# Prompt attention: reciprocal of the softmax sum applied to the weighted values instead of the probabilities

### What is the reference?

```python
def block(args):            # one block of 128 queries
    qb, start = args
    s = jnp.einsum('bqhd,bkhd->bhqk', qb, k) * scale
    q_pos = start + jnp.arange(Q_BLOCK, dtype=jnp.int32)
    s = jnp.where(key_pos[None, :] <= q_pos[:, None], s, -jnp.inf)
    p = jax.nn.softmax(s, axis=-1)
    ctx = jnp.einsum('bhqk,bkc->bqhc', p, ckv_f)
    return jnp.einsum('bqhc,chv->bqhv', ctx, w_uv_f)
```

### What was edited?

The probabilities are left unscaled. `norm` still inverts the row sums, and now copies the reciprocal of a head into 64 columns of a tile `spread` (128 queries by 2 heads x 64 columns). `mix` first transposes `spread` on TensorE into the second 128 columns of the output bank, so that the reciprocals lie as the weighted values do: value columns of the two heads on the partitions, queries on the columns. ScalarE copies the weighted values to `mixT` as before, and VectorE then multiplies them there by the transposed reciprocals (`scale_out`), in the order of its program before `norm` of an even item. `turn` waits for the exponentials alone. The output bank is free, and the pair's rows are ready to be stored, when `scale_out` is done.

```diff
--- before.py
+++ after.py
@@ -1404,11 +1404,12 @@
         pT = c.at("pT", [P, 2, 2, SEQ], F32, at + 4 * 4 * 512)
         at += 4 * 4 * 512 + 4 * 4 * SEQ
         nmax, total, inv = (c.at(n, [P, 4], F32, at + 32 * k) for k, n in enumerate(("nmax", "total", "inv")))
+        spread = c.at("spread", [P, 4, 2 * DV], F32, at + 96)
         T, S, O = banks[:, 0:2, :], banks[:, 2:6, :].rearrange("p b n -> p (b n)"), banks[:, 6:8, :]
-        scored, masked, maxed, exped, normed = (c.sem(n) for n in ("scored", "masked", "maxed", "exped", "normed"))
+        scored, masked, maxed, exped = (c.sem(n) for n in ("scored", "masked", "maxed", "exped"))
         inverted = c.sem("inverted")
         turned, kept = c.sem("turned"), c.sem("kept")
-        mixed, out_kept = c.sem("mixed"), c.sem("out_kept")
+        mixed, out_copied, out_kept = c.sem("mixed"), c.sem("out_copied"), c.sem("out_kept")
         mirror_step, norm_guessed, arm_made, arm_guessed, mirror_made = (
             c.sem("mirror_step"), c.sem("norm_guessed"), c.sem("arm_made"), c.sem("arm_guessed"), c.sem("mirror_made"))
         reflect_step, reflected = c.sem("reflect_step"), c.sem("reflected")
@@ -1440,7 +1441,7 @@
         REFLECT_AT = (8, 10, 12, 14)
         AFTER = {20: ("w", 0), 22: ("w", 1), 24: ("w", 2), 26: ("w", 3), 38: ("q", 0),
                  42: ("a", 0), 43: ("a", 1), 44: ("a", 2), 45: ("a", 3)}
-        units, first_unit, end_unit, normed_at, number = [], [], [], [], {}
+        units, first_unit, end_unit, number = [], [], [], {}
         for n, (hp, i, e) in enumerate(items):
             first_unit.append(len(units))
             units += [(n, a, min(4, i + 1 - a)) for a in range(0, i + 1, 4)]
@@ -1448,8 +1449,6 @@
             if n in AFTER:
                 number[AFTER[n]] = len(units)
                 units.append(AFTER[n])
-        for u in units:
-            normed_at.append((normed_at[-1] if normed_at else 0) + (len(u) == 3))
         MIXED = 4
 
         def score(pe, n):
@@ -1480,11 +1479,11 @@
             dve.wait_ge(exped, n + 1)
             b = slice(n % 4, n % 4 + 1)
             nc.vector.reciprocal(inv[:, b], total[:, b]).then_inc(inverted, 1)
-            dve.wait_ge(inverted, n + 1)
-            for u in range(first_unit[n], end_unit[n]):
-                _, a, m = units[u]
-                p = probs[:, span(n, a * P, (a + m) * P)]
-                nc.vector.tensor_scalar(p, p, inv[:, b], None, ALU.mult).then_inc(normed, 1)
+            dve.wait_ge(inverted, 2 * n + 1)
+            if n >= 8:
+                dve.wait_ge(mixed, n // 2 - 3)
+            nc.vector.tensor_copy(spread[:, (n // 2) % 4, (n % 2) * DV:(n % 2 + 1) * DV],
+                                  inv[:, b].to_broadcast([P, DV])).then_inc(inverted, 1)
 
         def exp(act, n):
             _, i, _ = items[n]
@@ -1599,7 +1598,7 @@
             def turn(n):
                 for u in range(first_unit[n], end_unit[n]):
                     _, a, m = units[u]
-                    pe.wait_ge(normed, normed_at[u])
+                    pe.wait_ge(exped, n + 1)
                     if u >= 2:
                         pe.wait_ge(kept, u - 1)
                     for j in range(m):
@@ -1613,6 +1612,8 @@
                 pe.wait_ge(kept, end_unit[2 * s + 1])
                 if s >= 2:
                     pe.wait_ge(out_kept, s - 1)
+                pe.wait_ge(inverted, 2 * (2 * s + 2))
+                nc.tensor.transpose(O[:, s % 2, P:2 * P], spread[:, s % 4, :], keep.ident[:])
                 for k in range(i + 1):
                     for e in range(2):
                         h = 2 * hp + e
@@ -1643,6 +1644,13 @@
         def vector(dve):
             step = self.dve_steps = Steps(dve, reflect_step)
 
+            def scale_out(s):
+
+                hp, i, _ = items[2 * s]
+                rows = keep.mixT[:, 4 + hp, i * P:(i + 1) * P]
+                dve.wait_ge(out_copied, s + 1)
+                nc.vector.tensor_tensor(rows, rows, O[:, s % 2, P:2 * P], ALU.mult).then_inc(out_kept, 1)
+
             def reflect(part):
                 q = keep.q_s[:, :, 0:DN]
                 big, none, ge = (keep.mirror[:, n, :] for n in (BIG, NONE, SIGN))
@@ -1663,9 +1671,13 @@
             for n in range(2, len(items)):
                 if n + 1 < len(items):
                     peak(dve, n + 1)
+                if n % 2 == 0 and n > MIXED:
+                    scale_out((n - 1 - MIXED) // 2)
                 norm(dve, n)
                 if n in REFLECT_AT:
                     reflect(REFLECT_AT.index(n))
+            for s in range((len(items) - 1 - MIXED) // 2, len(items) // 2):
+                scale_out(s)
 
         def scalar(act):
             def keep_p(n):
@@ -1680,7 +1692,7 @@
                 hp, i, _ = items[2 * s]
                 act.wait_ge(mixed, s + 1)
                 nc.scalar.activation(keep.mixT[:, 4 + hp, i * P:(i + 1) * P], O[:, s % 2, 0:P], ACT.Copy)\
-                  .then_inc(out_kept, 1)
+                  .then_inc(out_copied, 1)
 
             def guess_norm():
```

### What does the profiler show before the change?

How to read it: one execution, slowest core, us unless ns; L and a number is a source line. 1 busy time by engine, 2 the same in 40 slices (tenths; PEclk the granted TensorE clock), 3 DMA queues, 4 the chain that set the end, 5 groups by cost and what they waited for, 6 DMA issues and landing times.

```text
span 2152.1 us, 34019 instructions
## 1 busy us (share of the span) xinstructions
PE 2118.8 (98%) x12617; PEld 1777.7 (83%) x12617; DVE 1516.9 (70%) x2364; ACT 969.4 (45%) x2276; POOL 697.6 (32%) x769
## 2 busy tenths in 40 slices
PE   8999998999999999999999999999999999999999
PEld 6988666878787878787878778899999999987776
DVE  4447766888788888888878776677676676754345
ACT  5447665556565656565656553311111211233334
POOL 1754102575656656565657441000000000000000
PEclk9999999999999999999999999999999999999999
DMA  5200102260504031313223133411111111054353
GB/s 186 63 17 6 68 17 74 71 215 9 176 9 157 28 138 47 123 62 108 77 100 107 45 113 108 143 49 39 49 49 49 39 49 49 20 188 156 130 185 128
DMA packets 96675, 185.30 MB, mean 86 GB/s; under 512 B 9512, under 2 KB 65664, under 8 KB 88175
## 3 DMA queue, kind: packets, MB, share of 16 engines
q1 hardware_dynamic: 81085, 99.68, 14.1%
q0 software_dynamic: 15456, 83.88, 11.4%
HBM read 169.49 MB, written 14.36 MB: 85 GB/s over the span
## 4 chain that ended last, share of the span: by engine, by line
PE 93%; DVE 4%; ACT 1%; issue 1%; DMA 0%; another core or an unknown queue 0%; SPq 0%; ACTq 0%; DVEq 0%
PE in_banks L2173 32%; PE in_banks L2868 23%; PE in_banks L3178 11%; PE in_banks L2149 5%; PE in_banks L506 5%; PE in_banks L2244 4%; PE in_banks L2185 3%; PE in_banks L1462 2%; PE in_banks L1619 1%; PE in_banks L1606 1%; PE in_banks L927 1%; PE in_banks L937 1%; PE in_banks L971 1%; PE in_banks L3151 1%; DVE ca_cells L2700 0%
## 5 line engine op out<-in xcount | busy, mean ns | idle before, releaser
L2456 ACT ACTIVATE in_banks<-in_banks 128x512 f32<-128x512 f32 x512 | 298.2, 582 | 324.1 <-PE in_banks L2173 309.6
L2173 PE MATMUL in_banks<-cache_w_hi,ca_hi 128*128 128x512 f32 x1024 | 427.8, 418 | 5.5 <-DVE ca_lo L2546 4.9
L2700 DVE TENSOR_REDUCE ca_cells<-in_banks 128x8 f32<-128x512 f32 x512 | 351.9, 687 | 88.1 <-ACT in_banks L2456 72.0
L2173 PE MATMUL in_banks<-cache_w_lo,ca_hi 128*128 128x512 f32 x1024 | 403.0, 394 | 0.0
L2173 PE MATMUL in_banks<-cache_w_hi,ca_lo 128*128 128x512 f32 x1024 | 401.5, 392 | 0.0
L2173 PEld LDWEIGHTS in_banks<-cache_w_hi,ca_lo 128*128 128x128 f32 x1024 | 193.1, 189 | 46.6
L2173 PEld LDWEIGHTS in_banks<-cache_w_hi,ca_hi 128*128 128x128 f32 x1024 | 193.1, 189 | 44.0 <-DVE ca_lo L2546 10.1
L2037 POOL TENSOR_TENSOR ca_product<-cache_kpe,attn_q_row_odd 128x512 f32<-128x512 f32 x128 | 164.8, 1291 | 174.3 <-DVE ca_cells L2705 172.9
L2173 PEld LDWEIGHTS in_banks<-cache_w_lo,ca_hi 128*128 128x128 f32 x1024 | 193.7, 189 | 32.3
L2546 DVE TENSOR_TENSOR ca_lo<-in_banks,ca_hi 128x512 fp32r<-128x512 f32 x256 | 174.8, 683 | 59.9 <-ACT ca_hi L2353 58.5
L2037 POOL TENSOR_TENSOR ca_product<-cache_kpe,ca_q_row_even 128x512 f32<-128x512 f32 x128 | 164.7, 1294 | 140.2 <-DVE ca_cells L2705 136.1
(11 more groups left out here) (466 smaller groups left out, 4251.0 us busy)
## 6 DMA issues: line engine op xcount, KB each, us to landing
ca_down_raw<-in_w_down SPq DMA_DIRECT2D x44, 512.0 KB, 3.3
keep_w_uv<-in_w_gate SPq DMA_DIRECT2D x22, 512.0 KB, 3.9
ca_up_raw<-in_w_up SPq DMA_DIRECT2D x22, 512.0 KB, 3.7
keep_ctx<-in_w_down SPq DMA_DIRECT2D x22, 512.0 KB, 3.8
late_room<-in_x_prompt SPq DMA_DIRECT2D x8, 512.0 KB, 4.1
ca_m<-mixed_scratch SPq DMA_DIRECT2D x8, 512.0 KB, 4.0
ca_x<-in_x_prompt SPq DMA_DIRECT2D x8, 512.0 KB, 3.8
ca_w_raw<-in_w_o SPq DMA_DIRECT2D x16, 256.0 KB, 2.8
```

The source lines that it names most:

```text
L2173: last = nc.tensor.matmul(KK[:, t, :], x[:, n % 2, t, ck, :], w[:, par, ck, :], start=(m == 0), stop=(m == 5))
L2456: nc.scalar.activation(SQ[:, t, :], KK[:, t, :], ACT.Square).then_inc(squared, 1)
L2700: nc.vector.tensor_reduce(ss[:, par, 2 * n + t, :], SQ[:, t, :].rearrange("p (h d) -> p h d", d=DN), AX.X, ALU.add).then_inc(summed, 1)
```

### How fast was the old version?

| what | value |
|---|---|
| time, median of 3 | 2154.11 us (2154.0 to 2154.41) |
| the profiled execution: own time, span | 2154.16 us, 2152.1 us |
| TensorE busy in the span | 2118.8 us (98%) |
| VectorE | 1516.9 us (70%) |
| ScalarE | 969.4 us (45%) |
| GpSimd | 697.6 us (32%) |
| chain of waits, share of TensorE | 93% |
| prompt attention | about 213 to 370 us of the span |

### Did it help?

New time over old: 1.0075, so slower.

The changed kernel takes 2170.03 us (median of 4, 2169.82 to 2171.23) against 2154.26 us (median of 4, 2154.0 to 2155.32): a ratio of 1.0075, with a 95% interval of 1.0063 to 1.0087. It is slower by 15.8 us. The profiled execution took 2170.24 us with a span of 2168.2 us, 16.1 us more than before.

The account below looks back on a forecast made before the run. In the prompt attention TensorE was taken as the limit where probability blocks are wide, VectorE from 215 to 240 us. Terms -5 - 4 + 3.5 gave about -5 us, so 2149 us, range 2142 to 2157.

Parts of the forecast that it names:

- scaling of the probabilities left out: Prompt attention: removing VectorE's 96 scalings takes 5 us off the path, plus 3 to 4 us in wide blocks.
- 64 copies of the reciprocals: VectorE, prompt attention: some 0.2 us each, 13 us of work; in narrow blocks about what the scaling cost, nothing won.
- 32 transposes on TensorE: Prompt attention: 0.11 us each, 3.6 us, nearly all counting where TensorE is full, less where it waits.
- 32 products, their work alone: VectorE, prompt attention: 32 products of 128 columns at about 0.29 us, 9 us of work, with no term in the sum.
- the way to the other side: VectorE's product waits for ScalarE's copy, delaying the next maximum 0.3 us in 32 pairs: 10 us back, about 2159 us.
- VectorE would be relieved: Prompt attention: about 42 us of scalings removed, 13 us of copies and 9 us of products added; some 20 us lighter.
- turning a block would no longer wait for the scaling: Transposes' weight loads sat idle 13.9 us for the scalings; needing only exponentials, the path loses 5 us.
- the 3 to 4 us on top: Prompt attention, wide blocks: further gain where VectorE's throughput holds up the row maxima.

### Why was the prediction wrong?

Forecast were 2149 us, 5 us faster; measured were 2170.03 us, 15.8 us slower. The main cause is a new wait: VectorE multiplies an output only after ScalarE has copied it, and in VectorE's program that product stands before the next reciprocal and the next row maximum. With the same 32 products in the same places, but on tiles that need no copy by ScalarE, the kernel took 2159.34 us, 5.9 us above before; so the wait, with the later freeing of the output bank that comes of it, costs 9.9 us of the 15.8. With the whole change kept and only ScalarE's copies of the outputs and VectorE's products placed elsewhere, it took 2160.5 us, 7.0 us above before. TensorE's clock doesn't explain it: at the same mean clock of 0.997 the changed kernel took 2169.8 to 2171.2 us, the one without the wait 2159.1 to 2160.9 us. Point by point, in the order in which the parts were added:

| part | forecast | measured | from |
|---|---|---|---|
| scaling of the probabilities left out | -9 us | -5.3 us | 2153.46 to 2148.14 us |
| 64 copies of the reciprocals | about 0 | +2.2 us | -5.3 to -3.1 us beside before |
| 32 transposes on TensorE | +3.5 us | +8.5 us | -3.1 to +5.4 us |
| 32 products, their work alone | 0 | +0.5 us | +5.4 to +5.9 us |
| the products' wait for ScalarE | 0 in the sum, +10 us as the way to the other side | +9.9 us | +5.9 to +15.8 us |
| sum | -5 us | +15.8 us | |

Each time beside before is uncertain by 2 to 3 us either way, so the copies and the work of the products can't be told from each other or from nothing; the other three lines can. The kernel with the copies alone was timed on another chip than the others, each beside the kernel before there; on one and the same chip copies and transposes together cost 10.8 us (2148.14 to 2158.9 us).

- That VectorE would be relieved was right in direction: its busy time fell by 16.0 us (1516.9 to 1500.9), where 20 us were forecast. But busy time wasn't what the path needed.
- That turning a block would no longer wait for the scaling was right: 13.9 us of waiting weight loads went, and 3.5 us for the exponentials came. The gain was mis-sized, 5.3 us in place of 9: the 3 to 4 us on top, for maxima held up by VectorE's throughput, can't be found in it.
- The transposes were mis-sized: 0.11 us each, the weight load's busy time per transpose in runs of transposes, was taken for a transpose that stands alone between matmuls of another kind. Two of them lengthened the stretch of two weighted sums by 0.53 us, 0.27 us each, and 32 cost 8.5 us (7.2 us between executions of equal mean clock). With 0.27 us the forecast would have been about no change.
- The step that failed worst is the one that left the product's wait out of the sum and kept it as the strongest way to the other side. Its mechanism and its price were named as they came out (0.3 us in each of 32 pairs, 10 us), but it wasn't followed through the program. Following it shows that it had to come: at every odd item ScalarE copies an output only after it has copied the transposed probabilities of that item, while VectorE, in the step of the even item behind it, has taken its maximum and comes to the product at once. In the trace VectorE waited 32.7 us in 28 waits there, up to 3.5 us at a time, and the exponentials' wait for the row maxima rose from 7.4 to 24.7 us. The wait itself was sure and belonged into the sum; only its price was open, and that 0.3 us a pair came so near to it is in part luck, since the prediction worked that number out from nothing.
- The Trainium skill ("PSUM — Partial Sum Buffer", Engine vs sequencer instructions) states that VectorE's and ScalarE's queues are strictly first in, first out. The trace agrees: in 3.49 us of idle time, up to 282.58 us, VectorE did not take up the reciprocal behind the product, although the exponentials that it needs had ended at 278.67 us, nor, from 281.14 us on, the masking, whose scores had ended then.

What stays open: whether wait and transposes overlap. Without the transposes, and with the product reading another tile, the changed kernel took 2165.71 us in the median of 4, 11.8 us above before: 4.0 us less than with them, and not 8.5. But three of the four executions had a mean TensorE clock of 0.995 and took 2165.6 to 2167.1 us; the one with the changed kernel's 0.997 took 2160.95 us, 8.8 us less by the same count. So a lower clock may hide the transposes' full price there; one execution doesn't settle it.

### What carries over to other kernels?

When work moves from one engine to another, or behind another engine's result, write down for each new wait what the waiting engine has next in its program, and what the awaited engine does before the result; a wait of 3 us ahead of an instruction of 0.29 us holds up whatever stands behind it. The engine's busy time may fall while the path gets longer: look at who waits for its next result. Price an instruction that stands alone between others by the gap that a lone one leaves, not by its mean in a long run. And before two kernels are compared to a few microseconds, put executions of the same mean granted clock side by side: a difference of 0.002 stood beside 4.6 to 6.2 us here.

### What did the runs show of the hardware?

- A 128x128 float32 transpose on TensorE, at a granted clock of 1.00, starts every 0.12 us in a run of eight (252.09 to 253.02 us for eight, in the kernel without scaling), but a single one between scores and weighted sums lengthens TensorE's work by 0.27 us.
- The product of two 128x128 float32 tiles on VectorE took 286 to 290 ns in all 32 cases with one operand in PSUM and the other in SBUF. With both in SBUF the median was 292 ns and with the same SBUF tile twice 281 ns, but some took up to 1.15 and 1.00 us. The four slow ones with two different tiles (0.65, 0.80, 1.14 and 1.15 us) each ran beside a tensor_tensor of GpSimd. That GpSimd is the cause wasn't tested.
- The copy of one column over 64 columns took 196 ns in the median; a few beside running GpSimd instructions took up to 0.72 us and raise the mean to 224 ns in the changed kernel (213 ns in the one without transposes and products, with one of 1.04 us).
- TensorE's granted clock fell from 1.00 to 0.50 (2.4 to 1.2 GHz) for 3.4 us twice within the changed prompt attention, after idle times of 1.62 us (to 227.23 us) and 2.54 us (to 305.92 us). At 0.50 matmuls of 512 columns started every 0.43 us, at 1.00 every 0.23 us. In the kernel before it did not fall between 213 and 365 us.
